# A two-layer hybrid decoder trunk: six waits taken by bank, head or chunk, both layers written out, and another order of work at the start, at the layer change and at the end

**Trace summary.** The page is one execution under the profiler, slowest core; times in us unless marked ns, Lnnn a source line. Parts: engine busy times, 40 slices in busy tenths (PEclk is TensorE's granted clock), DMA queues, the critical chain, the costliest instruction groups (busy, mean ns, idle before and its releaser), DMA issues. The chain is left out here.

```text
span 2165.3 us, 44800 instructions
## 1 busy us (share of the span) xinstructions
PE 2106.9 (97%) x13336; PEld 1862.4 (86%) x13336; DVE 1644.8 (76%) x2903; ACT 1148.3 (53%) x1767; POOL 358.4 (17%) x341
## 2 busy tenths in 40 slices
PE   6999999999999999999989999999999999999998
PEld 5898889998888888888778988999988888888886
DVE  6766668989888676666676757699898886677776
ACT  6444554456666555455464445444566665555554
POOL 2110110000000233333230101100000003344541
PEclk9999999999999999999999999999999999999999
DMA  5544466775555777777634455576655558777775
GB/s 187 165 143 151 155 201 214 227 217 183 189 183 185 264 243 242 240 241 240 221 127 142 151 165 166 189 229 225 206 188 185 186 186 279 243 240 241 241 240 163
DMA packets 173979, 437.42 MB, mean 202 GB/s; under 512 B 19360, under 2 KB 84896, under 8 KB 172752
## 3 DMA queue, kind: packets, MB, share of 16 engines
q1 hardware_dynamic: 173232, 432.09, 62.0%
q0 software_dynamic: 672, 4.39, 0.6%
HBM read 399.70 MB, written 36.70 MB: 202 GB/s over the span
## 5 line engine op out<-in xcount | busy, mean ns | idle before, releaser
L777 DVE TENSOR_TENSOR w_lo<-raw,w_hi 128x1024 fp32r<-128x1024 f32 x680 | 843.4, 1241 | 311.4 <-ACT w_hi L745 197.2
L1481 PE MATMUL ps<-w_hi,act 128*128 128x512 f32 x2000 | 616.8, 389 | 2.4 <-DVE act L1166 2.4
L1211 PE MATMUL ps<-act,w_hi 128*128 128x512 f32 x1632 | 593.3, 404 | 0.0
L1212 PE MATMUL ps<-act,w_lo 128*128 128x256 f32 x1632 | 457.5, 280 | 0.0
L1202 PE MATMUL ps<-act,w_hi 128*128 128x256 f32 x2496 | 452.2, 283 | 4.9 <-DVE kT L795 3.0
L1481 PEld LDWEIGHTS ps<-w_hi,act 128*128 128x128 f32 x2000 | 375.4, 188 | 81.2 <-DVE act L1166 3.3
L745 ACT ACTIVATE w_hi<-raw 128x1024 fp32r<-128x1024 f32 x248 | 263.2, 1061 | 323.8 <-PE ps L1481 311.5
L1202 PEld LDWEIGHTS ps<-act,w_hi 128*128 128x128 f32 x2496 | 390.1, 192 | 5.8 <-issue 3.3
L1481 PE MATMUL ps<-w_lo,act 128*128 128x512 f32 x1000 | 389.0, 389 | 0.0
L1211 PEld LDWEIGHTS ps<-act,w_hi 128*128 128x128 f32 x1632 | 309.7, 190 | 66.2 <-DVE zT L784 0.7
L1202 PE MATMUL ps<-act,w_lo 128*128 128x256 f32 x1248 | 353.1, 283 | 0.0
(11 more groups left out here) (253 smaller groups left out, 2191.6 us busy)
## 6 DMA issues: line engine op xcount, KB each, us to landing
raw<-slabs SPq DMA_DIRECT2D x684, 512.0 KB, 3.7
h_park<-h_out SPq DMA_DIRECT2D x256, 128.0 KB, 1.7
h_in<-h_park SPq DMA_DIRECT2D x250, 128.0 KB, 3.9
memT<-mem POOLq DMA_DIRECT2D x2, 1024.0 KB, 6.4
skT<-sub_keys POOLq DMA_DIRECT2D x2, 1024.0 KB, 7.0
x_park<-xT SPq DMA_DIRECT2D x2, 1024.0 KB, 7.0
xT<-x_park SPq DMA_DIRECT2D x2, 1024.0 KB, 8.6
xT<-x SPq DMA_DIRECT2D x1, 1024.0 KB, 4.8
```

The lines of the kernel that those rows point to most:

```text
L777: nc.vector.tensor_tensor(w_lo[:, j].rearrange("p k c -> p (k c)"), raw[:, j, :], w_hi[:, j].rearrange("p k c -> p (k c)").bitcast(FP32), ...
L1211: nc.tensor.matmul(ps[:, j, :], w_hi[:, j, k, :], a[:, :, k, :], start=(k == 0), stop=False)
L1212: last = nc.tensor.matmul(ps[:, j, 0:T], w_lo[:, j, k, :], a[:, 0, k, :], start=False, stop=(k == KB - 1))
L1481: last = nc.tensor.matmul(ps[:, 2 * b + half, :], a[:, j, b * P:(b + 1) * P], w[:, j, 4 * half:4 * half + 4, :].rearrange("p k c -> p (k c)"),
```

**Timings so far.**

- runs (us): 2163.88, 2168.39, 2167.59; median 2167.59
- the profiled execution (us): 2166.97, of which its span, first to last instruction, is 2165.3
- mean granted TensorE clock: 0.993 of full
- busy: PE, PEld, DVE, ACT, POOL: 97%, 86%, 76%, 53%, 17%
- DMA: 437.42 MB, 202 GB/s over the span

**Reference program.**

```python
def reference(x, mem, ...):                       # x: 256 tokens of 1024, mem: 256 rows, DEPTH = 2, float32
    for l in range(DEPTH):
        h = rms_norm(x, g_mix[l])
        x = x + hybrid_mixer(h, w_in[l], ...)     # z = h @ w_in (3584 columns + 8 gates);
                                                  # gated convolution || chunkwise mLSTM, 4 heads; then @ w_out
        h = rms_norm(x, g_xattn[l])
        x = x + memory_cross_attention(h, rms_norm(mem, g_mem[l]), w_xq[l], w_xk[l], w_xv[l], w_xo[l])
        h = rms_norm(x, g_ffn[l])
        x = x + peer_ffn(h, w_pq[l], ...)         # 8 heads pick 16 of 16384 experts by product keys
    return rms_norm(x, g_final)

def rms_norm(x, g):
    return x * lax.rsqrt(jnp.mean(x * x, axis=-1, keepdims=True) + EPS) * g
```

**Change tried.** Both layers are written out in full (a Python loop over `layer`), so waits are on constants. PE waits at the six joints for what the next product reads or overwrites, bank by bank, head by head or half by half: `x_group` takes `free_at`, `group` and `wide_group` take `x_at`, the attention scores and the expert scores start on all but their last part, and the first two slabs of the attention output run on the operand's first half before the second half is waited for. The two mean squares at Z_Q and at the second keys move from between two slabs into the middle of one.

At the start SP issues the parameters, slab 0, x in four parts, and slabs 1 to 3; ACT splits slab 0, scales x, and only then takes slab 1, the squares, and slabs 2 and 3. The memory's load on POOL now waits for `slab_done` (two slabs of the layer multiplied) in place of x. At the layer change DVE makes the low parts of x's chunks between the sums into x; a one-column activation (`warm`) stands where ACT would load the function table. After the last layer no slabs are loaded, the gain is multiplied in while the factor is computed, and the output goes out in four stores of 256 KB.

```diff
-            sp.dma_start(xT[:], x).then_inc(x_loaded, 16)
-            for j in range(RING):
+            sp.dma_start(par[:], params[0]).then_inc(par_first, 16)
+            load(0, slabs[0])
+            for m in range(X_PARTS):
+                sp.dma_start(xT[:, 2 * m:2 * m + 2, :], x[:, 2 * m:2 * m + 2, :]).then_inc(x_loaded[m], 16)
+            for j in range(1, RING):
                 load(j, slabs[j])
...
-            with sp.Fori(0, DEPTH) as layer:
+            for layer in range(DEPTH):
...
-                for j in range(RING):
+                for j in range(RING if layer < DEPTH - 1 else 0):
...
-            with pool.Fori(0, DEPTH) as layer:
-
-                pool.wait_ge(x_ffn, layer * X_PARTS + X_PARTS)
-                settle(pool)
+            for layer in range(DEPTH):
+
+                pool.wait_ge(slab_done, layer * SLABS + 2)
                 pool.dma_start(memT[:], mem).then_inc(mem_loaded, 16)
                 sum_halves(layer, SUM_MIX, 1)
                 sum_halves(layer, SUM_MEM, 2)
...
+            scaled_copies_next()
+            first_hi(0)
+            for layer in range(DEPTH):
...
                     pre_part(k, G_MIX)
+                if layer == 0:
+                    first_hi(1)
                 squares(xT)
+                if layer == 0:
+                    first_hi(2)
+                    first_hi(3)
...
-                for m in range(X_PARTS):
-                    dve.wait_ge(y_mm, layer * 2 + m // 2 + 1)
-                    nc.vector.tensor_tensor(xT[:, 2 * m:2 * m + 2, :], xT[:, 2 * m:2 * m + 2, :],
-                                            pair(4, 8)[:, 2 * m:2 * m + 2, :], ALU.add).then_inc(x_ffn, 1)
-                lo_part(layer, SLABS, 0, RING - 1)
+                for half in range(2):
+                    dve.wait_ge(y_mm, layer * 2 + half + 1)
+                    for m in (2 * half, 2 * half + 1):
+                        nc.vector.tensor_tensor(xT[:, 2 * m:2 * m + 2, :], xT[:, 2 * m:2 * m + 2, :],
+                                                pair(4, 8)[:, 2 * m:2 * m + 2, :], ALU.add).then_inc(x_ffn, 1)
+                    if not last:
+                        for k in range(4 * half, 4 * half + 4):
+                            pre_rest(layer + 1, PRE_MIX, k, G_MIX)
+                if not last:
+                    lo_part(layer, SLABS, 0, RING - 1)
+                    gate_weights_lo(layer + 1)
...
+            for k in range(KB):
+                step.mark(nc.vector.tensor_scalar(xn[:, k, :], xT[:, k, :], par[:, G_MIX + k:G_MIX + k + 1], None, ALU.mult))
+            dve.wait_ge(root_ready, DEPTH * NORMS + 1)
+            step.link(nc.vector.reciprocal(rstd[:], rstd[:]))
+            for m in range(X_PARTS):
+                part = xn[:, 2 * m:2 * m + 2, :]
+                nc.vector.tensor_tensor(part, part, rstd[:].unsqueeze(1).to_broadcast([P, 2, T]),
+                                        ALU.mult).then_inc(out_ready, 1)
...
+                def mix_square(k):
+                    if k == KB // 2:
+                        mean_square(layer, SUM_MIX)
+
                 wide_group(layer, Z_Q, Z_Q, pre_2, (0, 1), pre_chunk)
-                mean_square(layer, SUM_MIX)
-                wide_group(layer, Z_Q, Z_Q, pre_2, (2, 3))
+                wide_group(layer, Z_Q, Z_Q, pre_2, (2, 3), mix_square)
...
-                pe.wait_ge(act_evac, layer * ACT_EVS + K_EV + 4 + RING)
-                x_group(layer, OUT_AT, 0)
-
-                x_mean_square(layer, SUM_OUT, 0)
-                pe.wait_ge(dve_evac, layer * DVE_EVS + OUT_SLABS + RING)
-                group(layer, K2_AT, K_EV + 4, mem_hi, mem_lo)
+                x_group(layer, OUT_AT, 0, free_at=K_EV + RING)
+
+                def out_square(k):
+                    if k == KB // 2:
+                        x_mean_square(layer, SUM_OUT, 0)
+
+                group(layer, K2_AT, K_EV + 4, mem_hi, mem_lo, before=out_square, x_at=0)
...
+                pe.wait_ge(act_evac, layer * ACT_EVS + PQ_EV + RING - 2)
+                for b in range(TB):
+                    for h in range(XH - 1):
+                        xs_product(b, h)
                 pe.wait_ge(act_evac, layer * ACT_EVS + PQ_EV + RING)
...
-                pe.wait_ge(dve_evac, (layer + 1) * DVE_EVS + RING)
...
-                wide_group(layer, PQ_AT, PQ_EV, pre_2, before=pre_chunk)
+                wide_group(layer, PQ_AT, PQ_EV, pre_2, before=pre_chunk, x_at=OUT_SLABS)
...
-                pe.wait_ge(act_evac, layer * ACT_EVS + U_EV + RING)
+                pe.wait_ge(act_evac, layer * ACT_EVS + U_EV + RING - 1)
```

More of the change, by code:

```diff
@@ L419, in _ @@
                         load_h(ds(g * RING + j + RING, 1), j)
-                for j in range(RING):
+                for j in range(RING if layer < DEPTH - 1 else 0):
                     sp.wait_ge(lo_ready[j], lo_count(layer, V_AT, V_SLABS // RING - 1))
[L423 to L429, removed]
+                    load(j, slabs[(layer + 1) * SLABS + j])
+            for m in range(X_PARTS):
+                sp.wait_ge(out_ready, m + 1)
+                sp.dma_start(out[:, 2 * m:2 * m + 2, :], xn[:, 2 * m:2 * m + 2, :]).then_inc(out_stored, 16)
+            sp.wait_ge(out_stored, X_PARTS * 16)
         @block.gpsimd
@@ L572, in _, with first_hi @@
                 nc.scalar.sem_inc(h_stored[s], 16)
-            for j in range(RING):
+            def first_hi(j):
                 act.wait_ge(raw_loaded[j], 16)
@@ L754, in next_layers @@
                                          ACT.Copy).then_inc(hi_ready, 1)
-                for j in range(RING - 1):
+                last = layer == DEPTH - 1
+                if not last:
+                    scaled_copies_next()
+                for j in range(0 if last else RING - 1):
                     next_layers(j)
@@ L854, in _, with first_lo @@
             nc.vector.sem_inc(hot_row_ready, 1)
[L855 to L857 removed]
+            def first_lo(j):
                 dve.wait_ge(hi_ready, j + 1)
@@ L871, in _ @@
                                         ALU.subtract).then_inc(wif_ready, 1)
+            first_lo(0)
+            dve.wait_ge(par_first, 16)
+            for k in range(KB):
+                pre_rest(0, PRE_MIX, k, G_MIX)
+            for j in range(1, RING):
+                first_lo(j)
+            gate_weights_lo(0)
+            dve.wait_ge(consts, 4)
+            for layer in range(DEPTH):
                 z_group(layer, Z_Q, (0, 1))
@@ L1408, in _ @@
                     last.then_inc(xo_mm, 1)
-                def ao_half(k):
-                    if k % 4 == 0:
-                        pe.wait_ge(act_ready, layer * (2 * USES) + 2 * USE_AO + k // 4 + 1)
-                x_group(layer, XO_AT, OUT_SLABS, ao_half)
-                pe.wait_ge(dve_evac, (layer + 1) * DVE_EVS + RING)
+                for half in range(2):
+                    for n in range(2):
+                        if half == 0:
+                            pe.wait_ge(lo_ready[n], lo_count(layer, XO_AT, 0))
+                            pe.wait_ge(dve_evac, layer * DVE_EVS + OUT_SLABS + n + 1)
+                        pe.wait_ge(act_ready, layer * (2 * USES) + 2 * USE_AO + half + 1)
+                        for k in range(4 * half, 4 * half + 4):
+                            for i, (w, a) in enumerate(((w_hi, act_hi), (w_lo, act_hi), (w_hi, act_lo))):
+                                last = nc.tensor.matmul(ps[:, n, 0:T], w[:, n, k, :], a[:, k, :],
+                                                        start=(k == 0 and i == 0), stop=(k == KB - 1 and i == 2))
+                        if half == 1:
+                            last.then_inc(slab_done, 1)
+                x_group(layer, XO_AT, OUT_SLABS, first=2)
                 def pre_chunk(k):
```

71 lines of the change are left out of this document (45 added, 26 removed).

**Forecast.** PE, busy 97% of the span, was taken as the bound, so gains come only from its gaps: 15.0 + 2.8 + 1.5 + 1.6 = 20.9 us off 2166.97 gives 2146 us, range 2138.5 to 2154.

**Effect.** Run time went down by 0.86%.

The changed kernel took 2146.72 us (median of 6 runs, 2143.16 to 2149.18) beside 2165.28 for the kernel before on the same chip: ratio 0.9914, 95% interval 0.99 to 0.9929, so faster by 18.6 us. The forecast was 2146.0. Run again later beside other kernels it took 2151.89 (2147.55 to 2153.79) against 2164.39, ratio 0.9936, 0.992 to 0.9951. Both medians lie in the range.

A forecast was written before the change was run, and what follows sets the result against it.

The forecast's parts named there:

- At nothing: Effects counted as zero: dropped register instructions, unused slabs' copies and subtractions at the end, the memory's load going out later.
- Joints: Six places per layer where PE waits (kT, qT, qpT, last sum into x, output operand, second keys' mean square): 15.0 us won.
- the joint of the second keys: Mean square before the second keys, moved into the middle of a slab: 0.75 us a layer goes, 1.5 in all.
- Start: Up to the first layer's product with ones: PE starts at 8.2 instead of 15.58, POOL holds the sums; net 2.8 us won.
- Layer change: Between the layers: ACT's gap and table load go, PE starts earlier, but POOL's load wait passes only 1.5 us of gain.
- End: After the last layer: no wait for unused slabs' split, shorter multiplications by the gain, half-size last store; 1.6 us won.
- Instruction supply: Rival: written-out layers make PE's longer program run dry at 3.05 us a stall, reaching 2172 us; chance 0.07.
- Stalls come back: Rival: freed time returns as waits on DVE at the attention output and after the second keys, 2153.6 us; chance 0.13.
- POOL not in the way: Rival: POOL's sums run once the squares are ready, in both layers, 5.7 and 3.0 us more won, 2137.4 us; chance 0.07.

The follow-up runs named there:

- early load: Changed kernel with POOL's memory load waiting for x, as before the change, instead of the second slab, still ahead of the sums: 2138.28, 2141.43 and 2140.56 us.
- written out alone: Kernel before with only the loop over the two layers written out on all five engines: 2156.95 us, ratio 0.996.
- joints with written-out layers: Kernel before with the six joints and the layers written out, nothing else: 2140.53 us, and 2139.26 us run again.

**Why the prediction was right.**

The total was right, by terms of which two hid errors and with some luck ("At nothing" below).

- **Joints, 15.0.** Alone they gave 14.6 (interval 9.1 to 16.9), and all named waits are gone. Right, and the joint of the second keys too: no wait is left there.
- **Start, 2.8.** The first product was forecast at 8.2 (8.04), PE out of work at 17.7 (17.35), the product with ones at 22.3 (23.26), the idle time at 4.6 (5.91). The step that POOL decides the start was right; its sums took 6.22 in place of 5.42, beside a split on DVE of 3.90. At the second norm 1.8 was left, within the bounds. What the prediction did not see is that the old start reaches that place at 51.26 and 51.73 once the layers are written out (first product at 14.29 and 14.77, beside 15.58 in the profile before): against these the new start wins nothing, with POOL's wait in it.
- **Layer change, 1.5.** The product with ones came 16.93 us after the first transposition of y, to the hundredth what it was before, with half a slab more of work ahead of it (1.4 in the forecast). 0.65 is left at the second norm. From the product with ones to there the changed kernel takes 29.11, and 27.00 in the early load's first layer, where no lower clock follows: 2.1 lost. Before it was 29.76, and 28.20 in the first layer without the lower clock: 1.6 lost. So the lower clock did not "stay" (0.55 became 0.50, at 0.55 us more), and the half slab was worth 1.2 and not 1.4. That the four microseconds won ahead would not pass POOL's wait was right; what the runs add is that the wait is the change's own: written out alone, with the old order on POOL, C falls by 5.2. By the rule of the Trainium skill ("Runtime: NRT & Kernel Launch", Instruction fetch mechanics) the gap should go with the branch back; the trace agrees, the 3.65 of "issue" ahead of ACT's first work there is 0.73 and ended by DVE.
- **End, 1.6.** E fell by 1.13 and the wait for y_nat, 0.45 from start to start, is gone: 1.6. Right.
- **At nothing.** The expert rows were not at nothing: the profiled execution of the changed kernel lost about 2.8 in B there (last section). Without that the 18.0 would be 20.8 of the 20.9; the start and the layer change are 1.0 and 0.85 short, and B and D make up for it by an amount in which two executions of the changed kernel differ anyway (1021.32 and 1018.20 in B, 1017.09 and 1023.37 in D). The long dip of the clock behind e_row, which no term holds either, fell into D before the change and into B after it (last section), one reason why B won so little and D so much. That the sum came out within 1 us is luck to that extent; the second median is 5.9 off.
- **A reading.** Data come at 1080.1 after one of the four sums into x (0.62 from 1079.45 on), not after two; the time itself was right.
- **Rivals.** Instruction supply: nothing of it, written-out layers are a gain. Stalls come back: no. POOL not in the way: not in this kernel, but as a kernel it exists, the early load. It takes 2138 to 2141, 22 to 27 us less than the kernel before on its chip, where that rival's sum held 29.6 and 2137.4. The 2172 of the instruction stalls was too low by 1.5 (nine stalls of 3.05 less 20.9 are 6.55); nothing rests on it.

Why the joints with written-out layers are as quick as the early load, which starts 6.7 us sooner, stays open. Part of the answer is in B, in most profiles with the new start by the slower pace of the expert rows (last section); whether it is so in the timed executions no trace shows. It is not the whole answer: of the two that ran beside each other ("again" in the table), the early load was profiled at the faster pace in both layers. It is 5.4 ahead in A, 0.7 in D and 1.1 in E, and behind by 3.2 in B and 0.9 in C, in all 3.1 ahead in span, while its median is 2.2 behind. Which of the two is the better kernel is not settled; both beat the changed one: beside the kernel before on their own chips they took 22 to 27 us less, the changed one 18.6 and 12.5.

**What to carry to other kernels.**

An earlier start is worth only what the next thing in line lets pass: follow the first product on to the first wait that all later work goes through, here the sums on POOL, and look at what stands ahead of these in that engine's own program. A wait that is put on an in-order engine to time one transfer delays everything written behind it; place what others wait for ahead of it. And try the plain part of a change alone: the loop written out and the joints, without the reorderings, were faster than the whole change.

**What the runs showed of the hardware.**

**One stretch, two paces.** In this window of the expert input rows PE waits for nothing and its granted clock is 1.00, and yet its pace was one of two. Two executions of the same kernel (the early load, its second and its first run; columns as in the earlier trace rows); first the second run:

```profile
500.00:700.00 200.00, 200.00 (x1588) 173.91 (x1587) 178.79 (x339) 126.45 (x227) 0.59 (x1) 1.00 0.56 185
```

Then the first:

```profile
500.00:700.00 200.00, 200.00 (x1565) 172.53 (x1564) 176.64 (x335) 124.35 (x225) 0.59 (x1) 1.00 0.56 183
```

PE does 1.4% fewer products in the same 200 us, 2.8 us over such a stretch; DMA is the same. In the first layer the lower count stands in seven of the eight profiles with the new start and in none of the six with the old, in the second layer in five of the fourteen. What sets it was not tried. It may be part of why the two medians of the changed kernel differ by 5 us; its two profiles do differ in it in the second layer (the slower pace in the second of them alone).

**A wait's price beyond itself.** Behind 4.9 us without work PE did 13 products in 3.7 us at a granted clock of 0.50, in the same length behind 5.91 us 17 at 0.70. Later in the first layer, behind the wait of 2.2 for e_row at 66.04, a longer stretch at 0.72 follows, which no term of the prediction held:

```profile
66.00:78.00 12.00, 11.96 (x50) 9.86 (x51) 9.65 (x17) 6.50 (x10) 0.00 (x0) 0.72 0.42 131
```

The kernel before has none there (66 products from 66.00 to 78.00, at 1.00) and one in its second layer, behind a wait of 2.1 for e_row:

```profile
1139.40:1151.00 11.60, 11.60 (x49) 9.53 (x50) 9.25 (x17) 6.11 (x10) 0.00 (x0) 0.71 0.41 135
```

**The first products are slow at a full recorded clock.** From its first product on PE did 11 products in 3.7 us while the record says 1.00, where it did 23 from 27.60 to 31.30. The kernel before did 11 too in its first 3.7. What holds them back was not tried:

```profile
8.10:11.80 3.70, 3.70 (x11) 3.14 (x12) 3.35 (x8) 3.44 (x6) 0.00 (x0) 1.00 1.02 414
```

**DVE and POOL side by side.** A split of 1.23 alone takes 2.4 beside POOL's sums and took 3.90 while the memory's load was landing as well; POOL's sums took 5.4 to 6.3. What the load has in that, against the sums, was not separated.
